# Level products of a chunked recurrence over the later half of each block, with one predicated copy per level

## The diff under test

At each level the moving operand of a tile's product is only the later half of each block (64 strided columns), the 8 results lie side by side in one PSUM bank, and one predicated copy, with the output and the mask strided in the same way, takes them all.

```diff
@@ def take_scores(l, h):
                     wait_alone(dve, s_g, h * (LEVELS + 1) + l + 2)
-                    for b in range(2):
-                        v.did(dve.copy_predicated(
-                            sc[:, 4 * b:4 * b + 4], over(masks[:, l], 1, [P, 4, P]),
-                            ps[:, GR[(l + 1) % 2] + b].rearrange("p (c t) -> p c t", t=P)))
-                    v.done()
+                    half = 1 << l
+                    later = sc[:, :, :].rearrange("p c (b w) -> p c b w", w=2 * half)[:, :, :, half:]
+                    mask = masks[:, l].rearrange("p (b w) -> p b w", w=2 * half)[:, :, half:]
+                    v.then(dve.copy_predicated(
+                        later, over(mask, 1, [P, NT, P // (2 * half), half]),
+                        ps[:, GR[(l + 1) % 2]].rearrange("p (c b w) -> p c b w", c=NT, w=half)))
                     dve.nop().then_inc(s_ge, 1)
@@ def gram(n, h):
+                    half = 1 << (n - 1) if n else 0
                     for i in range(NT):
                         out = ps[:, GR[n % 2] + i // 4, (i % 4) * P:(i % 4 + 1) * P]
...
                             s = lev[:, (n - 1) % LB, i * P:(i + 1) * P]
-                            last = pe.matmul(out, s, s, start=True, stop=True)
+                            later = s.rearrange("p (b w) -> p b w", w=2 * half)[:, :, half:]
+                            last = pe.matmul(ps[:, GR[n % 2], i * (P // 2):(i + 1) * (P // 2)], s, later, start=True, stop=True)
...
-V_STEPS = 62
+V_STEPS = 55
```

## The program it belongs to

```python
# q, k, log_f: (B, H, S, dk) float32; S_t = diag(f_t) S_{t-1} + k_t outer v_t,  o_t = S_t^T q_t
cum = jnp.cumsum(gc, axis=2)
diff = jnp.where(tri, cum[:, :, :, None, :] - cum[:, :, None, :, :], -jnp.inf)
scores = jnp.einsum('bhtk,bhtsk,bhsk->bhts', qc, jnp.exp(diff), kc)
out = (jnp.einsum('bhts,bhsv->bhtv', scores, vc)
       + jnp.einsum('bhtk,bhkv->bhtv', qc * jnp.exp(cum), state))
```

## Where the time went without the edit

| | before |
|---|---|
| time, median of 3 runs | 1542.51 us (1542.43 to 1543.57) |
| span of the profiled execution | 1541.1 us |
| the profiled execution's own time | not listed apart; the span stands for it |
| TensorE busy | 1321.5 us (86%) |
| VectorE busy | 876.1 us (57%) |
| ScalarE busy | 579.0 us (38%) |
| recurrence, from the first to the last level copy | 157.0 to 442.4 us |

### Profiler output for the unedited kernel

One profiled execution on the slowest core, in us unless ns is written; L12 is line 12 of the kernel. 1 busy time (PEld: TensorE's weight loads), 2 busy tenths in 40 slices (PEclk: granted clock), 3 DMA queues, 4 the chain that ended last, 5 costly groups with the idle time before them and its releaser, 6 DMA issues. The chain is left out here.

```text
span 1541.1 us, 20725 instructions
## 1 busy us (share of the span) xinstructions
PE 1321.5 (86%) x6495; PEld 1062.9 (69%) x6496; DVE 876.1 (57%) x1183; ACT 579.0 (38%) x1100; POOL 209.0 (14%) x159
## 2 busy tenths in 40 slices
PE   5897989898937999999998789946999999999970
PEld 3364676757936778877786578835778888888750
DVE  3344878789762434443435444467765765557855
ACT  4113332323322354335434312116654644446620
POOL 0000000000014512442244000001000000000104
PEclk9998999999978999999998599957999999999985
DMA  9311111100016222112212122328996766666968
GB/s 339 72 28 28 28 28 27 27 0 0 1 47 241 76 76 75 54 27 68 75 54 110 30 76 88 122 93 282 368 356 223 274 231 246 246 237 245 360 230 327
DMA packets 120384, 212.47 MB, mean 138 GB/s; under 512 B 33152, under 2 KB 49560, under 8 KB 120352
## 3 DMA queue, kind: packets, MB, share of 16 engines
q1 hardware_dynamic: 107968, 166.96, 31.7%
q0 software_dynamic: 7920, 28.84, 5.0%
q10 hardware_dynamic: 4464, 16.25, 2.6%
HBM read 179.54 MB, written 32.51 MB: 138 GB/s over the span
## 5 line engine op out<-in xcount | busy, mean ns | idle before, releaser
L160 PE MATMUL ps<-wq,hT 128*128 128x192 f32 x1024 | 182.7, 333 | 14.2 <-ACT cols L933 8.4
L160 PEld LDWEIGHTS ps<-wq,hT 128*128 128x128 f32 x1024 | 167.8, 192 | 20.2 <-ACT cols L933 13.7
L1080 DVE TENSOR_TENSOR ps<-ps,causal 128x128 f32<-128x128 f32 x64 | 19.1, 299 | 193.0 <-PE ps L1125 190.1
L730 PE MATMUL ps<-cols,hT 128*128 128x256 f32 (+1 forms) x512 | 114.3, 381 | 7.6 <-ACT ug L468 7.6
L727 PE MATMUL ps<-hT,cols 128*128 128x512 f32 x256 | 117.3, 615 | 3.4 <-PEq L199 3.4
L730 PEld LDWEIGHTS ps<-cols,hT 128*128 128x128 f32 x512 | 96.1, 190 | 22.5 <-ACT ug L468 8.8
L1512 DVE TENSOR_TENSOR low_d<-raw_d,high_d 128x1024 fp32r<-128x1024 f32 x64 | 74.1, 1219 | 46.6 <-ACT high_d L1507 46.6
L727 PEld LDWEIGHTS ps<-hT,cols 128*128 128x128 f32 x256 | 49.6, 198 | 61.9 <-issue 61.9
L1507 ACT CAST high_d<-raw_d 128x1024 fp32r<-128x1024 f32 x64 | 62.3, 1046 | 72.1 <-issue 55.5
L914 POOL TENSOR_TENSOR wada<-wada,scol 128x4096 f32<-128x4096 f32 x8 | 56.1, 7017 | 239.9 <-PE ps L1161 219.2
L1512 DVE TENSOR_TENSOR low_g<-raw_g,high_g 128x1024 fp32r<-128x1024 f32 x64 | 74.1, 1219 | 23.0 <-ACT high_g L1507 18.7
(11 more groups left out here) (328 smaller groups left out, 2715.3 us busy)
## 6 DMA issues: line engine op xcount, KB each, us to landing
raw_g<-in_w_gate_dram SPq DMA_DIRECT2D x16, 2048.0 KB, 10.9
raw_u<-in_w_up_dram SPq DMA_DIRECT2D x16, 2048.0 KB, 11.3
raw_d<-in_w_down_dram SPq DMA_DIRECT2D x16, 2048.0 KB, 14.9
wada<-in_w_ada_dram SPq DMA_DIRECT2D x12, 2048.0 KB, 13.2
y_dram<-y ACTq DMA_DIRECT2D x23, 512.0 KB, 7.0
cols<-in_w_in_dram SPq DMA_DIRECT2D x16, 512.0 KB, 5.2
y_dram<-blank POOLq DMA_DIRECT2D x15, 512.0 KB, 11.6
wq<-in_w_in_dram SPq DMA_DIRECT2D x24, 256.0 KB, 4.2
```

The costliest lines, as they stand in the source:

```text
L160: last = pe.matmul(ps[:, bank, 0:3 * DH], c["hT"][:, k, i * P:(i + 1) * P], c["wq"][:, k].rearrange("p a d -> p (a d)"), start=(k == 0), s ...
L730: last = pe.matmul(out[:, 0:width], c["hT"][:, k, (u - 4) * P:(u - 3) * P], wv[:, k, 0:width], start=(k == 0), stop=(k == KD - 1))
L1080: v.then(dve.tensor_tensor(d, d, c["causal"][:, :], ALU.add))
```

## Expected

A head was taken to end by VectorE's chain with its seven copies. Copies give 17 us less 2 lost at level 2, so 15, plus 2 from TensorE's shorter wait: 1542.5 - 15 - 2 = 1525.5 us, range 1519 to 1534.

## Measured

The edit saved 0.83% of the run time.

The kernel after takes 1529.13 us in the median of 4 runs (1528.26 to 1531.81), beside 1542.47 us before: 13.3 us less, a ratio of 0.9917 with a 95% interval of 0.99 to 0.9933. The profiled execution took 1528.26 us, with a span of 1526.6 us.

A forecast was written before the change was run, and what follows sets the result against it.

The forecast's parts named there:

- each of 28 copies gives 0.61 us: VectorE's copies, all levels: one copy of 0.72 us replaces a pair of 1.33 us, saving 0.61 us per level.
- strides are free: The copy's strided access costs nothing, since the exponents, strided down to single elements, take 0.69 us for 512 columns.
- The term of 17 us: VectorE's chain in the heads: 28 levels at 0.61 us each make 17 us, before the level-2 loss.
- level 2's gain is lost in three heads: Behind the level-2 copy VectorE waits for ScalarE's exponential, so that copy's gain is lost in three heads, 2 us.
- a loop pass gains 3.7 us and the last 4 us: Head passes: 0.61 us saved per level, with level 2's saving lost in three heads; 15 us from the copies overall.
- the halved moving columns do next to nothing on TensorE: Level products on TensorE: weight loads of about 0.11 us set the pace; halved columns shorten only the last product's tail.
- a shorter wait spares part of the half-clock stretch behind it: Output products after TensorE's wait run at half pace; a shorter wait spares 0 to 5 us over three heads, counted 2.
- its way to the slower side: Slow strided copies or moving reads at low levels, or a lower TensorE clock, end near 1550 us; slower 0.03.

## Afterwards

### Why the prediction was right, and where it was too high

I had forecast 1525.5 us, within 1519 to 1534; the kernel takes 1529.1 us. The main cause is the forecast one: before, each loop pass ended with TensorE waiting 3.73 us for VectorE's last copy, and VectorE ran almost without a gap from the level-0 copy to it. One copy of 512 columns (0.72 us) in place of two (1.33 us) shortens this chain, which runs from the start of the level-0 copy to the end of the level-6 copy, and TensorE's wait behind it fell to 1.95 us. With the copy alone changed and the products at their 128 columns, the kernel took 1530.1 us, ratio 0.9904 beside 0.9917 for the whole change; with the products alone changed it was slower, 1548.4 us, ratio 1.0032. With the copy changed at levels 3 to 6 alone the ratio was 0.9917 again, and the chain 56.95 us against 56.87 for the whole change and 59.42 before. So in the three loop passes four of the seven levels carry the gain.

**That each of 28 copies gives 0.61 us: wrong for 8 of them.** The forecast read from the exponents, which write single elements in strides in 0.69 us, that strides are free. A predicated copy that writes runs of one or two elements takes 1.30 and 1.24 us, as long as the pair it replaced. With the output packed the same copies took 0.73 and 0.67 us; with the mask packed they did not change. The term of 17 us was mis-sized by 4 heads x (1.30 + 1.24 - 2 x 0.72) = 4.4 us. In the three loop passes most of this would not have arrived anyway: with the packed output VectorE waited 1.23 us for ScalarE's exponential of the next projection, 0.81 us more than with the strided output, and the chain shrank by 0.28 us.

**That level 2's gain is lost in three heads: right.** In a loop pass VectorE waits behind that copy for ScalarE's exponential, and the wait grew from 0.39 to 1.00 us. With levels 0 to 2 alone changed the chain took 59.35 us, against 59.42 before. In the last pass, where there is no such wait, level 2 gave its 0.7 us (from the level-0 to the level-3 copy 23.20 us, before 23.92).

**That a loop pass gains 3.7 us and the last 4 us: too high.** The forecast sum comes to 3.7 us in a loop pass; passes 1 and 2 gained 2.6 each, and the two slow copies are the difference. In the last pass VectorE reaches the end of the level-3 copy only 1.35 us sooner (from 398.60 to 435.52 us before, from 387.50 to 423.07 after), since levels 0 and 1 give nothing and two levels their 0.6 to 0.7 us each; from there TensorE's last two products set the pace, and the copies of levels 5 and 6 wait for them (1.58 and 2.69 us, before 1.08 and 0.80). The whole last pass took 0.8 us more (55.71 us, before 54.89), where 4 us less were forecast.

**That the halved moving columns do next to nothing on TensorE: right for the pace, wrong for the clock.** Sixteen matmuls of a level at full clock took 1.90 us at 64 columns and 1.95 us at 128, so the moving columns do not set the pace. The Trainium skill, page "TensorE: Matmul & The Clock Gate", section "LDWEIGHTS (loading the stationary operand)", has a load's time follow the columns of the weights: by its formula about 107 ns for 128 columns, an estimate; the loads here stand 0.111 us apart, which agrees. But in the last pass, after a wait of 5.8 to 8.0 us, the last two level products with 64 columns ran at the lower level (granted clock 0.50) throughout, 7.06 us, in all four kernels that have them; they took 5.66 to 6.38 us in the four with 128 columns. The output products behind them followed at a mean clock of 0.69, 5.41 us against 3.81. With the copy alone changed the last pass took 53.41 us, so the halved columns cost it 2.3 us. The changed products alone made the kernel 0.32% slower. The forecast had this only as its way to the slower side. What makes the clock rise sooner at 128 columns was not tried apart.

**That a shorter wait spares part of the half-clock stretch behind it, 2 us in all: 0.8 us, and the rest luck.** From the first output product to the next transposes pass 0 took 6.07 to 6.14 us in the three kernels where TensorE had waited 3.7 to 3.8 us, and 5.30 us in the four where it had waited 1.9 to 2.0 us: 0.8 us spared. In pass 2 it was 5.30 us after a wait of 3.73 us before and of 1.95 us after, so nothing was spared, and in pass 1 the same (5.31 and 5.30). The kernel after did better in pass 0, 3.67 us at full clock, behind a wait of only 0.99 us. That wait was not the shorter copies' doing alone: 16 projection matmuls had run partly at the lower clock (5.41 us in place of 3.72), so TensorE came late and had less left to wait. The same happened with the copy alone changed, but in pass 2, and in two more of the kernels in pass 1. Where it falls is chance as far as these runs show.

In sum, the recurrence ended 10.3 us sooner in the profiled execution (437.49 against 447.77 us). The shorter chain of the three loop passes is 7.5 us of it, where the forecast had 11. Another 3.3 us fell in pass 0 with TensorE's clock, part of it by luck, and the last pass cost 0.8 us. In the median the kernel is 13.3 us faster. The rest of the profiled difference, 4.2 us, lies in code that is the same. Eight profiles of that code, before, after and in the experiments, spread from 1089.1 to 1096.4 us. So the path was right, two terms were too large (the chain, and the last pass, which had the wrong sign), and that the total came as near as 3.6 us is partly luck.

### What to carry to other kernels

Price an instruction from rows of the same operation with the same output pattern: that one operation writes strided elements for free says nothing of another. Where a chain alternates with other engines, give each saving its own check, because the next wait in the chain may swallow it: in the loop passes here three of seven levels gave nothing, one by ScalarE and two by the copy itself. And cutting the columns of a product whose pace is set by its weight loads saves no time, while it may hold the clock down. Here the copy alone, with the products at 128 columns, gives the same gain within the noise (1530.1 and 1529.1 us) and a last pass 2.3 us shorter.

### What the runs showed of the hardware

- A predicated copy of 512 columns from PSUM to SBUF takes 0.69 to 0.75 us with runs of 4 or more elements in the output, and 1.30 and 1.24 us with runs of one and two; packed, 0.73 and 0.67 us. A strided mask made no difference (packed, the copies still took 1.30 and 1.24 us, and with the packed output they were short under a strided mask). With a strided source in PSUM too they took 1.29 and 1.23 us and 0.72 us at level 2; whether single elements from PSUM would slow a copy whose output is packed was not tried. The exponents, a plain TENSOR_TENSOR, write the same strides into SBUF in 0.69 us. The Trainium skill, page "Advanced Engine Details and Errata", section "SBUF Cachelines", has lines of 16 bytes, with two hits on a line enough for full speed. At levels 0 and 1 two of the four elements of each line are taken, so by that rule nothing should slow down. The mask and the exponents agree; the predicated output does not, and here the measurement decides. Why it differs was not tried.
- At full clock, float32 matmuls with 128 weight columns follow each other at 0.11 us whether 64 or 128 columns move (16 in 1.90 and 1.95 us).
- TensorE's granted clock fell to the lower level for part of the output products in 19 of the 20 loop passes (eight profiles) in which it had waited 1.87 to 3.79 us before them, and stayed at 1.00 in all four in which it had waited 0.99 or 1.00 us. It is not fixed by the wait alone: in the kernel with levels 0 to 2 changed, output products after a wait of 3.74 us ran at full pace once, 3.68 us to the next transposes instead of 5.30.
- A stretch at the lower clock can be free where the engine has slack, and shorten what follows: the passes with the slow projections and the wait of 0.99 us took 81.2 to 81.4 us in three kernels, and the other of passes 1 and 2 in the same kernels 82.5 to 82.6 us.
